# Causal mask of the diagonal tiles: a bias per key in an exponential split at 64 columns, instead of a mask product on TensorE

## The chip, the cores and the metric

The kernel runs on one Trainium2 chip, on all 8 of its NeuronCores. Each core takes one of the 8 batch elements and works alone: there is no traffic between cores. A core has five engines with instruction streams of their own, ordered against each other by semaphores: TensorE (PE; its weight loads are listed as PEld), VectorE (DVE), ScalarE (ACT), GpSimd (POOL) and SyncE (SP), which here only issues transfers. The metric is the device time of the slowest core in microseconds.

## The reference, cut to what matters

Two layers of one block over x (2048 tokens by 1024 per core). In each layer the normalised input is projected once, three token mixers (differential attention, causal pooling, gated MLP) work on parts of the result, and merge gates and an output projection follow. The change is in the attention alone, and there in the mask:

```
mask = key_chunk[None, :] <= q_chunk[:, None]      # chunks of 64 tokens
s = einsum('bhmqd,bhmkd->bhmqk', qb, k) * scale    # scale = 64 ** -0.5 = 0.125
s = where(mask, s, -inf)
p = softmax(s)
a = p[:, :, 0] - lam * p[:, :, 1]
```

There are 4 heads, each with two maps (m = 0, 1) of head dimension 64. A query sees all keys of its own chunk of 64 tokens and of every earlier chunk.

## The kernel before, in words

**Stages.** The front (normalise, transpose, the projections V and GA) is followed, in each layer, by the attention, the pooling mixer, the gated MLP and the merge with the output projection. The order of every engine is written out by hand, and PSUM's 8 banks are passed between the engines by one "full" and one "drained" semaphore for each bank.

**Tiles of the attention.** Scores are computed transposed: keys on the 128 partitions, queries along the free dimension. A tile (`ITEMS`) is one head, one block `qb` of 512 queries and one block `kt` of 128 keys, both maps in one: 160 tiles in a layer. A block of queries needs its `4 * qb` full key tiles and then four diagonal ones, numbered r = 0 to 3, in which only the queries from column `c0 = 128 * r` on are computed: 512, 384, 256 and 128 columns for each map. So a layer has 16 diagonal quadruples (4 heads by 4 blocks), 64 diagonal tiles, and the kernel 32 and 128. In the first 64 columns of a diagonal tile the upper 64 keys (partitions 64 to 127) belong to the chunk after that of the queries, and must not count. In all later columns every key counts.

**Mask before.** On a diagonal tile, PE adds to the two score products (L368) two small ones (L374, 64 columns each) with the constant matrices `MA` and `MB`: they add -30000 to the 64 by 64 corner of each map in PSUM. Then one activation on ACT (L611) writes `PTB` = exp(0.125 * s) for both maps and all columns, up to 128 x 1024 elements.

**Order of the work.** PE goes by pairs of tiles (80 in a layer): scores of pair p + 1 (`scores`, two tiles in banks 0, 1 and 2, 3), then the products of `PTB` with V of pair p (`weighted`, L388, 130 columns each, 16 for two full tiles), then one filler for pair p (`FILLS`): half a unit of the Q and K projection (L335, four products of 512 columns) or four transposes of a finished block (L352). The last ten pairs of a layer have one filler between them. Two waits tie PE to ACT in every pair: the scores of the first tile of pair p + 1 need the banks that the exponential of the first tile of pair p drains, and those of the second tile need the exponential of the second tile of pair p. The products of pair p stand behind both. Pairs are such that a quadruple is always two whole pairs: (r = 0, r = 1) and (r = 2, r = 3).

The semaphores of the banks are passed by the helpers `wait_full` and `drain` on ACT and `open_pair` on PE, which is where "the exponential" releases "the scores". `VPP` is a table of vectors with one value a partition, loaded by SP in the front; `MA` and `MB` are loaded by POOL in the front.

Of the kernel before, what the change touches and what calls it, by code (L numbers as in the profile page):

```python
# [6 lines left out]
F32 = mybir.dt.float32  # L7
BF16 = mybir.dt.bfloat16
AF = mybir.ActivationFunctionType
ALU = mybir.AluOpType  # L10

L = 2
# [7 lines left out]
NPP = 33  # L20
# [90 lines left out]
def build():  # L111
    nc = bass.Bass("TRN2", target_bir_lowering=False)
    M = Mem()

    def din(name, shape):
        return nc.dram_tensor(name, shape, F32, kind="ExternalInput").ap()
# [6 lines left out]
    M.sgu_w_d = din("sgu_wT", [L, 128, 4, 128])  # L123
    M.vec_pp_d = din("vec_pp", [128, L * NPP])
    M.pre_g_d = din("pre_g_rep", [128, L, 1024])
# [6 lines left out]
    M.rcnt_d = din("rcnt", [128, 4, 16])  # L132
    M.mask_a_d = din("mask_a", [128, 128])
    M.mask_b_d = din("mask_b", [128, 64])
    M.y_d = nc.dram_tensor("y", [T, D], F32, kind="ExternalOutput").ap()
    M.x1_d = nc.dram_tensor("x1", [T, D], F32, kind="Internal").ap()

    sb = nc.alloc_sbuf_tensor
# [8 lines left out]
    M.IDENT = sb("IDENT", [128, 128], BF16)  # L147
    M.VPP = sb("VPP", [128, L * NPP], F32)
    M.PW = sb("PW", [128, 4, 128], BF16)
# [11 lines left out]
    M.LAMV = sb("LAMV", [128, L, 4, 64], F32)  # L161
    M.MA = sb("MA", [128, 128], BF16)
    M.MB = sb("MB", [128, 64], BF16)
    M.NHALF = sb("NHALF", [128, 4], F32)
# [25 lines left out]
    sem = nc.alloc_semaphore  # L190
    S = Mem()

    S.vpp, S.rcnt, S.ident, S.mask = sem("vpp_in"), sem("rcnt_in"), sem("ident_in"), sem("mask_in")
    S.xin = [sem(f"x_in{s}") for s in range(NX)]
# [49 lines left out]
def pe_program(nc, M, S, B, last_use):  # L244
    pe = nc.tensor
    PS, HT, RING = M.PS, M.HT, M.RING
# [78 lines left out]
    for l in range(L):  # L325
# [30 lines left out]
        def scores(p):  # L356

            for i in range(2):
                g = 2 * p + i
                h, qb, kt, r = ITEMS[g]  # L360
                c0 = 128 * max(r, 0)
                b0 = 2 * i
                wait_drained(("QK", l, h, 4 + kt // 4))
                wait_drained(("QK", l, h, qb))
                open_pair(("S", l, g), b0)
                for m in range(2):
                    rows = slice(64 * m, 64 * m + 64)
                    ins = pe.matmul(out=PS[:, b0 + m, c0:512], lhsT=M.QK[rows, h % 2, 1, kt * 128:(kt + 1) * 128],  # L368
                                    rhs=M.QK[rows, h % 2, 0, qb * 512 + c0:(qb + 1) * 512],
                                    start=True, stop=(r < 0), skip_group_check=True)  # L370
                if r >= 0:
                    for m in range(2):
                        rows = slice(64 * m, 64 * m + 64)
                        ins = pe.matmul(out=PS[:, b0 + m, c0:c0 + 64], lhsT=M.MA[rows, :], rhs=M.MB[rows, :],  # L374
                                        start=False, stop=True, skip_group_check=True)
                filled(ins, ("S", l, g))
# [15 lines left out]

        if l == 0:
            pe.wait_ge(S.mask, 32)
        for n, (h, u) in enumerate(FIRST_QK):
# [68 lines left out]
        for g in range(4):  # L464
            ins = pe.matmul(out=PS[:, 3, g * 128:(g + 1) * 128], lhsT=M.LNB[:, g * 128:(g + 1) * 128],
                            rhs=M.SW[:, g, :], start=True, stop=True, skip_group_check=True)
        filled(ins, ("MXB", l))
        u = 8
        for t in range(NT):
            pe.wait_ge(S.vnb, 16 * l + t + 1)  # L470
            open_bank(("MX", l, t), t % 4)
            for g in range(4):
                ins = pe.matmul(out=PS[:, t % 4, g * 128:(g + 1) * 128], lhsT=M.VNB[:, t % 2, g * 128:(g + 1) * 128],
                                rhs=M.SW[:, g, :], start=True, stop=True, skip_group_check=True)
# [11 lines left out]
        for hf in range(2):  # L486
            for c in range(8):
                W = weights(l, f"C{hf}_{c}")
                for tbl in range(2):
                    tb = 2 * hf + tbl  # L490
                    for n in range(3):
                        b = rr % 8
# [15 lines left out]
                    for n in range(3):  # L508
                        b = rr % 8
# [40 lines left out]
def act_program(nc, M, S, B):  # L550
    act = nc.scalar
    PS = M.PS

    def wait_full(key):
        b, n = B.at[key]
        act.wait_ge(S.full[b], n)
        return b

    def drain(ins, b):
        ins.then_inc(S.drained[b], 1)  # L560
# [43 lines left out]
    for l in range(L):  # L604
        act.wait_ge(S.lam, 4 * l + 2)
        act.activation(out=M.CS[:, l, 2:4], in_=M.CS[:, l, 0:2], func=AF.Exp).then_inc(S.lam_exp, 1)
        for g, (h, qb, kt, r) in enumerate(ITEMS):

            c0 = 128 * max(r, 0)
            b = wait_full(("S", l, g))  # L610
            drain(act.activation(out=M.PTB[:, g % 4, :, c0:512], in_=PS[:, b - 1:b + 1, c0:512], func=AF.Exp,  # L611
                                 scale=0.125), b)
# [357 lines left out]
def pool_program(nc, M, S, B, last_use):  # L970
# [47 lines left out]
    for t in range(NT):  # L1018
        if t == 2:
            s, n = ring_slot(0, "V")  # L1020
            pool.wait_ge(S.ring[s], n)
            load()
        root_x(0, t)
        if t == 9:
            load()
        if t == 12:
            load()
        if t == 14:
            pool.dma_start(out=M.MA[:], in_=M.mask_a_d).then_inc(S.mask, 16)
            pool.dma_start(out=M.MB[:], in_=M.mask_b_d).then_inc(S.mask, 16)  # L1030
    for l in range(L):
# [137 lines left out]
def _prep_weights(inp):  # L1169
# [22 lines left out]
    sgu_wT = np.ascontiguousarray(np.asarray(inp["sgu_w"], f).transpose(0, 3, 1, 2))  # L1192
    vec = np.zeros((128, L * NPP), f)
    for l in range(L):
# [9 lines left out]

    mask_a, mask_b = np.zeros((128, 128), f), np.zeros((128, 64), f)
    mask_a[0, 64:] = mask_a[64, 64:] = 1.0
    mask_b[0, :] = mask_b[64, :] = -30000.0
    rc = np.zeros((4, 16), f)
    for g in range(4):
# [8 lines left out]
        "ident": np.eye(128, dtype=f), "rcnt": rep(rc),  # L1218
        "mask_a": mask_a, "mask_b": mask_b,
    }  # L1220
# [14 lines left out]
```

## Time and profile before

| | |
|---|---|
| time, two runs | 1517.8 and 1601.49 us, median 1559.64 us |
| profiled execution, its own time | 1519.46 us |
| its span on the slowest core (core 7) | 1518.4 us |
| spans of all cores | 1511.0 to 1518.4 us |
| granted TensorE clock, mean of a core | 0.985 to 0.991 of full |
| PE, ACT busy in the span | 92%, 45% |
| attention of layer 0 and of layer 1 | 106.3 to 298.4 us, 841.8 to 1034.0 us |

The profile is one execution, read on its slowest core. "Busy" of PE is a union of overlapping products, so it says little on how much of a stretch a group of products takes. Idle time is listed with what ended it ("<-"). A row of the timeline gives start and length of a run of equal instructions, and its end is their sum.

### The profile page before, as it was taken

What the parts mean: (1) busy time and instruction counts of PE and PEld (TensorE: products, weight loads), DVE (VectorE), ACT (ScalarE), POOL (GpSimd) and SP (SyncE); (2) the same over time, 40 slices, a digit from 0 to 9 for tenths busy, and PEclk for the clock granted to TensorE, in tenths of its full rate; (3) what the DMA queues carried; (4) which work ended last, traced back from release to release, by engine and by line L of the source; (5) the groups of instructions that cost most, each with busy time, mean ns of one, the idle gap of its engine ahead of it and who ended that gap; (6) DMA issues with size and microseconds to landing.
All of it is one profiled execution on the core that took longest, in us unless ns stands there. A gap on an engine that the chain in (4) does not pass through costs nothing.

```text
span 1518.4 us, 26796 instructions; the slowest of 8 cores (1511.0 to 1518.4 us)
## 1 busy us (share of the span) xinstructions
PE 1395.8 (92%) x8744; PEld 684.0 (45%) x8744; DVE 658.9 (43%) x1384; ACT 681.5 (45%) x958; POOL 468.4 (31%) x524
## 2 busy tenths in 40 slices
PE   1999889899999999899999899989999999989995
PEld 1545455544444444444444455544444444434442
DVE  1535655594243224522281465467534422342224
ACT  2647666645452223522253666675545322222222
POOL 1211121142052335533360111123403333443335
PEclk8999999999999999999999999999999999999998
DMA  8531011104123436753443011101241233585414
GB/s 182 147 64 29 2 29 29 30 11 115 32 35 64 90 56 156 185 101 61 91 158 64 15 30 29 30 2 39 33 113 32 52 75 70 96 234 108 80 29 166
DMA packets 23314, 112.49 MB, mean 74 GB/s; under 512 B 3344, under 2 KB 4112, under 8 KB 16272
## 3 DMA queue, kind: packets, MB, share of 16 engines
q0 software_dynamic: 10224, 65.88, 24.4%
q1 hardware_dynamic: 12816, 44.38, 8.4%
q8 instruction: 78, 1.28, 0.4%
q10 hardware_dynamic: 144, 0.52, 0.2%
q14 instruction: 52, 0.43, 0.1%
HBM read 159.88 MB, written 16.78 MB: 116 GB/s over the span
## 4 chain that ended last, share of the span: by engine, by line
PE 75%; DVE 9%; issue 6%; POOL 4%; ACT 4%; DMA 2%; DVEq 0%; POOLq 0%; ACTq 0%; SPq 0%
PE PS L497 22%; PE PS L284 17%; PE PS L515 11%; PE PS L291 7%; PE PS L335 6%; PE PS L388 5%; PE PS L368 3%; PE PS L531 3%; ACT PTB L611 2%; POOL XR L1109 2%; DVE OT L946 2%; DVE T L810 2%; DVE OUN L814 2%; DVE T L818 1%; DMA RING<-w_in_p 1%
## 5 line engine op out<-in xcount | busy, mean ns | idle before, releaser
L497 PE MATMUL PS<-HT,RING 128*128 128x512 bf16 x1536 | 345.4, 381 | 8.5 <-DVE OT L946 8.5
L611 ACT ACTIVATE PTB<-PS 128x1024 bf16<-128x1024 f32 (+1 forms) x320 | 267.7, 893 | 124.1 <-PE PS L368 81.9
L284 PE MATMUL PS<-HT,RING 128*128 128x512 bf16 x1280 | 290.3, 383 | 0.3 <-issue 0.2
L695 ACT ACTIVATE GT<-PS,VPP 128x512 bf16<-128x512 f32 x192 | 131.5, 687 | 349.2 <-PE PS L497 349.1
L933 DVE TENSOR_TENSOR M<-PS,GT 128x512 f32<-128x512 f32 x192 | 132.7, 692 | 355.8 <-PE PS L515 258.4
L497 PEld LDWEIGHTS PS<-HT,RING 128*128 128x128 bf16 x1536 | 150.7, 98 | 192.0 <-issue 14.0
L284 PEld LDWEIGHTS PS<-HT,RING 128*128 128x128 bf16 x1280 | 125.0, 99 | 147.6 <-issue 6.3
L1090 POOL TENSOR_TENSOR M<-M 128x512 f32<-128x512 f32 x64 | 80.6, 1259 | 262.8 <-DVE M L933 262.8
L388 PE MATMUL PS<-VA,PTB 128*128 128x130 bf16 x2176 | 150.7, 221 | 0.1
L335 PE MATMUL PS<-HT,RING 128*128 128x512 bf16 x512 | 129.0, 379 | 17.8 <-DVE YA L791 10.0
L388 PEld LDWEIGHTS PS<-VA,PTB 128*128 128x128 bf16 x2176 | 123.6, 98 | 38.8 <-issue 36.4
L368 PE MATMUL PS<-QK 64*128 64x512 bf16 (+3 forms) x640 | 99.6, 350 | 23.2 <-ACT PTB L611 22.0
L291 PE MATMUL PS<-RING,HT 128*128 128x512 bf16 x512 | 118.5, 387 | 0.8 <-DMA RING<-w_in_p 0.8
L531 PE MATMUL PS<-RING,MG 128*128 128x512 bf16 x512 | 113.6, 379 | 2.5 <-DVE OT L946 2.4
L1047 POOL TENSOR_SCALAR OR<-OSS 128x4 f32<-128x4 f32 x32 | 6.1, 192 | 322.4 <-DVE T L818 322.4
L1098 POOL TENSOR_TENSOR MG<-M 128x512 bf16<-128x512 f32 x64 | 80.9, 1264 | 64.8 <-DVE M L933 64.8
L786 DVE CAST QK<-PS 128x512 bf16<-128x512 f32 x64 | 44.2, 690 | 99.8 <-PE PS L335 99.7
L531 PEld LDWEIGHTS PS<-RING,MG 128*128 128x128 bf16 x512 | 49.4, 98 | 63.4 <-issue 4.9
L291 PEld LDWEIGHTS PS<-RING,HT 128*128 128x128 bf16 x512 | 50.1, 100 | 58.7 <-issue 4.8
L756 DVE SCALAR_TENSOR_TENSOR XS<-XR,RSX,GREP 128x1024 bf16<-128x1024 f32 x32 | 55.2, 1725 | 46.4 <-POOL RSX L1003 46.4
L797 DVE COPY OS<-PS 128x390 f32<-128x390 f32 (+1 forms) x96 | 46.7, 515 | 65.2 <-PE PS L388 64.7
L368 PEld LDWEIGHTS PS<-QK 64*128 64x128 bf16 x640 | 30.5, 93 | 96.7 <-issue 87.4
(103 smaller groups left out, 1452.5 us busy)
## 6 DMA issues: line engine op xcount, KB each, us to landing
RING<-w_c POOLq DMA_DIRECT2D x32, 1152.0 KB, 9.0
XR<-x SPq DMA_DIRECT2D x48, 512.0 KB, 5.1
RING<-w_in_p POOLq DMA_DIRECT2D x14, 1024.0 KB, 8.1
RING<-w_out_p POOLq DMA_DIRECT2D x8, 1024.0 KB, 8.4
x<-XR SPq DMA_DIRECT2D x16, 512.0 KB, 3.0
y<-XR SPq DMA_DIRECT2D x16, 512.0 KB, 3.0
RING<-w_in_p POOLq DMA_DIRECT2D x8, 512.0 KB, 5.2
GREP<-post_g_rep SPq DMA_DIRECT2D x2, 512.0 KB, 7.5
```

The costliest lines, as they stand in the source:

```text
L284: ins = pe.matmul(out=PS[:, b, :], lhsT=W[:, k, col0:col0 + 128], rhs=HT[:, k, tb * 512:(tb + 1) * 512], start=(k == 0), stop=(k == 7))
L291: ins = pe.matmul(out=PS[:, b, :], lhsT=HT[:, k, t * 128:(t + 1) * 128], rhs=W[:, k, :], start=(k == 0), stop=(k == 7))
L335: ins = pe.matmul(out=PS[:, b, :], lhsT=holder[h][:, k, col0:col0 + 128], rhs=HT[:, k, tb * 512:(tb + 1) * 512], start=(k == 0), stop=(k = ...
L368: ins = pe.matmul(out=PS[:, b0 + m, c0:512], lhsT=M.QK[rows, h % 2, 1, kt * 128:(kt + 1) * 128], rhs=M.QK[rows, h % 2, 0, qb * 512 + c0:(q ...
L388: ins = pe.matmul(out=PS[:, b, c:c + 130], lhsT=M.PTB[:, g % 4, m, j * 128:(j + 1) * 128], rhs=M.VA[:, kt, h, 0:130], start=first, stop=(r ...
L497: ins = pe.matmul(out=PS[:, b, :], lhsT=W[:, (n * 8 + k) * 128:(n * 8 + k + 1) * 128], rhs=HT[:, k, tb * 512:(tb + 1) * 512], start=(k == ...
L515: ins = pe.matmul(out=PS[:, b, :], lhsT=W[:, o:o + 128], rhs=Ys[n][:, k, tb * 512:(tb + 1) * 512], start=(k == 0), stop=(k == 3))
L531: ins = pe.matmul(out=PS[:, b0 + hc, :], lhsT=M.MG[:, k, tl * 128:(tl + 1) * 128], rhs=Wo[hc][:, k, :], start=(k == 0), stop=(k == 7))
L611: drain(act.activation(out=M.PTB[:, g % 4, :, c0:512], in_=PS[:, b - 1:b + 1, c0:512], func=AF.Exp, scale=0.125), b)
L695: drain(act.activation(out=M.GT[:, n, :], in_=PS[:, b, :], func=AF.Sigmoid, bias=pp(l, n * 8 + c)), b)
L933: drain(dve.tensor_tensor(out=(M.M0, M.M1, M.M1)[n][:], in0=PS[:, b, :], in1=M.GT[:, n, :], op=ALU.mult), b)
L1098: pool.tensor_tensor(out=M.MG[:, c, tbl * 512:(tbl + 1) * 512], in0=M.M0[:], in1=M.M1[:], op=ALU.add).then_inc(S.mg, 1)
```

## The change

The mask matrices, their loads and the mask products go. On each diagonal tile ACT instead runs two activations. The first covers the 64 columns from `c0` on of both maps and takes as its bias a column of `VPP` that is 0 on partitions 0 to 63 and -30000 on partitions 64 to 127. The second covers the columns behind them with no bias, and only it releases the bank. Full tiles keep their one activation. `VPP` grows by one column.

```
-                                    start=True, stop=(r < 0), skip_group_check=True)
-                if r >= 0:
-                    for m in range(2):
-                        rows = slice(64 * m, 64 * m + 64)
-                        ins = pe.matmul(out=PS[:, b0 + m, c0:c0 + 64], lhsT=M.MA[rows, :], rhs=M.MB[rows, :],
-                                        start=False, stop=True, skip_group_check=True)
+                                    start=True, stop=True, skip_group_check=True)
...
-        if l == 0:
-            pe.wait_ge(S.mask, 32)
...
             b = wait_full(("S", l, g))
+            if r >= 0:
+                act.activation(out=M.PTB[:, g % 4, :, c0:c0 + 64], in_=PS[:, b - 1:b + 1, c0:c0 + 64], func=AF.Exp,
+                               scale=0.125, bias=M.VPP[:, L * NPP:L * NPP + 1])
+                c0 += 64
             drain(act.activation(out=M.PTB[:, g % 4, :, c0:512], in_=PS[:, b - 1:b + 1, c0:512], func=AF.Exp,
                                  scale=0.125), b)
...
-        if t == 14:
-            pool.dma_start(out=M.MA[:], in_=M.mask_a_d).then_inc(S.mask, 16)
-            pool.dma_start(out=M.MB[:], in_=M.mask_b_d).then_inc(S.mask, 16)
...
-    vec = np.zeros((128, L * NPP), f)
+    vec = np.zeros((128, L * NPP + 1), f)
+    vec[64:, L * NPP] = -30000.0
```

The order of PE at the start of the attention (scores of the first quadruple, r = 0 to 3, and the first products with V), before:

```order
L368 MATMUL PS<-QK 128x512 x2
L374 MATMUL PS<-MB,MA 128x64 x2
L368 MATMUL PS<-QK 128x384 x2
L374 MATMUL PS<-MB,MA 128x64 x2
L368 MATMUL PS<-QK 128x256 x2
L374 MATMUL PS<-MB,MA 128x64 x2
L368 MATMUL PS<-QK 128x128 x2
L374 MATMUL PS<-MB,MA 128x64 x2
L388 MATMUL PS<-VA,PTB 128x130 x14
```

and now:

```order
L364 MATMUL PS<-QK 128x512 x2
L364 MATMUL PS<-QK 128x384 x2
L364 MATMUL PS<-QK 128x256 x2
L364 MATMUL PS<-QK 128x128 x2
```

The scores keep their places and shapes; the eight small products between them are gone, and the products with V follow as before. PE issues 256 products fewer in all.

The order of ACT at the same place (the first quadruple and the two full tiles behind it), with what each instruction waits for, before:

```order
L611 ACTIVATE PTB<-PS 128x1024 [waits bank_full1]
L611 ACTIVATE PTB<-PS 128x2x384 [waits bank_full3]
L611 ACTIVATE PTB<-PS 128x2x256 [waits bank_full1]
L611 ACTIVATE PTB<-PS 128x2x128 [waits bank_full3]
L611 ACTIVATE PTB<-PS 128x1024 [waits bank_full1]
L611 ACTIVATE PTB<-PS 128x1024 [waits bank_full3]
```

and now:

```order
L601 ACTIVATE PTB<-PS,VPP 128x2x64 [waits bank_full1]
L604 ACTIVATE PTB<-PS 128x2x448
L601 ACTIVATE PTB<-PS,VPP 128x2x64 [waits bank_full3]
L604 ACTIVATE PTB<-PS 128x2x320
L601 ACTIVATE PTB<-PS,VPP 128x2x64 [waits bank_full1]
L604 ACTIVATE PTB<-PS 128x2x192
L601 ACTIVATE PTB<-PS,VPP 128x2x64 [waits bank_full3]
L604 ACTIVATE PTB<-PS 128x2x64
L604 ACTIVATE PTB<-PS 128x1024 [waits bank_full1]
L604 ACTIVATE PTB<-PS 128x1024 [waits bank_full3]
```

Each diagonal activation has become two, the first of which waits for the bank and reads `VPP`; the elements in all are the same. ACT issues 128 activations more. DVE and SP keep their order, and POOL issues two transfers fewer.

## Rows read from the trace of the kernel before

**Rows 1.** The page, busy us, share of the span and instructions; the chain
```profile
PE 1395.8 (92%) x8744; PEld 684.0 (45%) x8744; DVE 658.9 (43%) x1384; ACT 681.5 (45%) x958; POOL 468.4 (31%) x524
...
PE 75%; DVE 9%; issue 6%; POOL 4%; ACT 4%; DMA 2%; DVEq 0%; POOLq 0%; ACTq 0%; SPq 0%
```

**Rows 2.** Attention of layer 0: length, busy us of PE, PEld, DVE, ACT, POOL, clock
```profile
106.30:298.40 192.10, 170.09 (x1821) 99.13 (x1821) 103.90 (x348) 133.86 (x160) 35.98 (x49) 1.00 0.12 24
```

**Rows 3.** Groups by shape: busy us, mean ns of one | idle before
```profile
L695 ACT ACTIVATE GT<-PS,VPP 128x512 bf16<-128x512 f32 x192 | 131.5, 687 | 349.2 <-PE PS L497 349.1
...
L374 PE MATMUL PS<-MB,MA 64*128 64x64 bf16 x256 | 24.6, 189 | 0.0
...
L641 ACT ACTIVATE YB<-PS 128x512 bf16<-128x512 f32 x32 | 18.9, 597 | 27.7 <-PE PS L284 27.7
...
L611 ACT ACTIVATE PTB<-PS 128x256 bf16<-128x256 f32 x32 | 12.2, 380 | 0.7 <-PE PS L374 0.3
...
L368 PE MATMUL PS<-QK 64*128 64x128 bf16 x64 | 7.3, 219 | 5.9 <-ACT PTB L611 5.2 <-issue 0.5
```

**Rows 4.** Waits: who waited for whom, us in total, times, longest
```profile
ACT PTB L611 <- PE PS L368: 81.9, 74, 2.0
...
PE PS L368 <- ACT PTB L611: 22.0, 50, 1.2
```

**Rows 5.** Timeline of PE and ACT, a pair of full tiles without mask
```profile
110.83 0.61 PE L368 MATMUL PS<-QK 64*128 64x512 bf16 x4
...
111.32 1.02 ACT L611 ACTIVATE PTB<-PS 128x1024 bf16<-128x1024 f32 x1 [1.73 <-PE PS L368]
...
111.37 0.23 PE L388 MATMUL PS<-VA,PTB 128*128 128x130 bf16 x1
```

**Rows 6.** Timeline of PE and ACT, one quadruple with its masks
```profile
115.71 0.39 PE L368 MATMUL PS<-QK 64*128 64x512 bf16 x2
...
116.23 1.02 ACT L611 ACTIVATE PTB<-PS 128x1024 bf16<-128x1024 f32 x1 [1.12 <-PE PS L374]
...
116.25 1.08 PE L388 MATMUL PS<-VA,PTB 128*128 128x130 bf16 x16
...
118.13 0.28 PE L368 MATMUL PS<-QK 64*128 64x256 bf16 x2
...
118.46 0.34 PE L388 MATMUL PS<-VA,PTB 128*128 128x130 bf16 x3
```

**Rows 7.** Timeline of ACT, two activations back to back, without and with a bias column
```profile
128.83 1.94 ACT L611 ACTIVATE PTB<-PS 128x1024 bf16<-128x1024 f32 x2 [1.94 <-PE PS L368]
...
305.14 1.09 ACT L641 ACTIVATE YB<-PS 128x512 bf16<-128x512 f32 x2
...
459.91 1.27 ACT L695 ACTIVATE GT<-PS,VPP 128x512 bf16<-128x512 f32 x2
```

**Rows 8.** Timeline, exponential of r = 1, then scores of r = 3: no slack
```profile
132.19 0.80 ACT L611 ACTIVATE PTB<-PS 128x768 bf16<-128x768 f32 x1
...
133.24 0.23 PE L368 MATMUL PS<-QK 64*128 64x128 bf16 x2 [0.38 <-ACT PTB L611]
```

**Rows 9.** The same two, where there is slack
```profile
117.15 0.80 ACT L611 ACTIVATE PTB<-PS 128x768 bf16<-128x768 f32 x1
...
118.28 0.22 PE L368 MATMUL PS<-QK 64*128 64x128 bf16 x2
...
150.67 0.83 ACT L611 ACTIVATE PTB<-PS 128x768 bf16<-128x768 f32 x1
...
152.45 0.22 PE L368 MATMUL PS<-QK 64*128 64x128 bf16 x2
...
166.10 0.80 ACT L611 ACTIVATE PTB<-PS 128x768 bf16<-128x768 f32 x1
...
167.42 0.23 PE L368 MATMUL PS<-QK 64*128 64x128 bf16 x2
```

More of the change, by code:

```diff
@@ L123, in build @@
     M.sgu_w_d = din("sgu_wT", [L, 128, 4, 128])
-    M.vec_pp_d = din("vec_pp", [128, L * NPP])
+    M.vec_pp_d = din("vec_pp", [128, L * NPP + 1])
     M.pre_g_d = din("pre_g_rep", [128, L, 1024])
@@ L132, in build @@
     M.rcnt_d = din("rcnt", [128, 4, 16])
-    M.mask_a_d = din("mask_a", [128, 128])
-    M.mask_b_d = din("mask_b", [128, 64])
     M.y_d = nc.dram_tensor("y", [T, D], F32, kind="ExternalOutput").ap()
@@ L147, in build @@
     M.IDENT = sb("IDENT", [128, 128], BF16)
-    M.VPP = sb("VPP", [128, L * NPP], F32)
+    M.VPP = sb("VPP", [128, L * NPP + 1], F32)
     M.PW = sb("PW", [128, 4, 128], BF16)
@@ L161, in build @@
     M.LAMV = sb("LAMV", [128, L, 4, 64], F32)
-    M.MA = sb("MA", [128, 128], BF16)
-    M.MB = sb("MB", [128, 64], BF16)
     M.NHALF = sb("NHALF", [128, 4], F32)
@@ L191, in build @@
     S = Mem()
-    S.vpp, S.rcnt, S.ident, S.mask = sem("vpp_in"), sem("rcnt_in"), sem("ident_in"), sem("mask_in")
+    S.vpp, S.rcnt, S.ident = sem("vpp_in"), sem("rcnt_in"), sem("ident_in")
     S.xin = [sem(f"x_in{s}") for s in range(NX)]
@@ L1203, in _prep_weights @@
     lam = np.stack([np.asarray(inp[k], f) for k in ("lambda_q1", "lambda_k1", "lambda_q2", "lambda_k2")], axis=1)
-    mask_a, mask_b = np.zeros((128, 128), f), np.zeros((128, 64), f)
-    mask_a[0, 64:] = mask_a[64, 64:] = 1.0
-    mask_b[0, :] = mask_b[64, :] = -30000.0
     rc = np.zeros((4, 16), f)
@@ L1218, in _prep_weights @@
         "ident": np.eye(128, dtype=f), "rcnt": rep(rc),
-        "mask_a": mask_a, "mask_b": mask_b,
     }
```

## The prediction, made before the changed kernel was run

> **What bounds the kernel now.** I read the page's busy times first. PE is busy 1395.8 of 1518.4 us and ACT 681.5, and the chain that ended last runs 75% through PE and 4% through ACT [rows 1]. The change touches only the attention, so the share that counts is that of its stretch. Layer 0's takes 192.10 us, in which PE is busy 170.09 us, at a granted clock of 1.00 (the 2.4 GHz level), and ACT 133.86 us [rows 2]; layer 1's looks the same, 192.2 us long. So ACT has 58 us of idle time a layer, and over the kernel 81.9 us of its idle time end with score products of PE [rows 4]. PE is ahead of ACT nowhere for long, but it does wait for the exponential: 50 times, 22.0 us in all [rows 4]. What a longer exponential costs is decided at these waits. The average load of ACT does not tell it.
>
> Of the 22.0 us, 5.2 us stand before the scores of tiles r = 3 [rows 3]. These scores wait for the exponential of r = 1, one tile pair back, because both use banks 2 and 3. The timeline shows the mechanism: the exponential of r = 1 starts at 132.19 and lasts 0.80, so it ends at 132.99; the scores of r = 3 start at 133.24 [rows 8]. From the end of an exponential to the start of what it releases is thus 0.25 us. Where the scores start later than that, the difference is slack.
>
> **Removed: the mask products.** The page gives them 24.6 us busy, 256 of them [rows 3], but that is not what they hold up: they overlap their neighbours. From the first score of a pair of full tiles to its first product with V there are 0.54 us (110.83 to 111.37) [rows 5], of which four products of 512 columns, two at a time on the two halves of the rows, stream 2 x 0.213 = 0.427 (512 columns at 2.4 GHz), and 0.113 are fixed. For the pair r = 0, 1 of 1024 - 128 = 896 columns this gives 0.373 + 0.113 = 0.49; the row shows 0.54 (115.71 to 116.25), so its four mask products cost 0.05 us. For r = 2, 3 it gives 0.160 + 0.113 = 0.27; the row shows 0.33 (118.13 to 118.46), so 0.06 [rows 6]. I take 0.055 us a pair: 64 pairs, 3.5 us, if PE is the bound everywhere. Part of it also shortens the way through ACT: from the first score to the start of its exponential it is 0.49 us without a mask (110.83 to 111.32) and 0.52 with one (115.71 to 116.23) [rows 5, 6], 0.03 us, and the mask between the scores of r = 3 and the next products is another 0.03.
>
> The Trainium skill, TensorE: Matmul & The Clock Gate, section Back-to-back issue gap, puts a floor of about 25 ns under the distance of two starts however few the columns. An estimate by it would be 4 x 0.025 = 0.10 us a pair and 6.4 us in all, not 3.5; the forecast would come out about 1.5 to 3 us lower. The rows above speak for half of it, since products on different halves of the rows run side by side.
>
> **Added: 128 activations.** The elements stay the same, so each costs its fixed part and what the bias column adds. Two activations of 1024 elements take 1.94 us, the length of one being 1.02: start to start 0.92. Two of 512 take 1.09 with 0.60 of one: 0.49 [rows 3, 5, 7]. The slope is 0.43 / 512 = 0.84 ns an element, and 0.49 - 0.43 = 0.06 us is fixed. With a bias column one of 512 takes 0.687 instead of 0.597, and two take 1.27: 0.58 start to start, so 0.09 more both ways [rows 3, 7]. So a diagonal tile costs ACT 0.06 + 0.09 = 0.15 us more, a pair 0.30, and all 128 tiles 19.2 us.
> Bounds: if the column cost nothing here, 0.06 a tile (a pair 0.12). If the short activation shows its whole length, 0.380 of a 256-element one [rows 3], less 128 x 0.84 ns = 0.107, plus 0.09 = 0.36, less the 0.107 that the second one saves, 0.25 a tile (a pair 0.50). I take 0.15, since the back-to-back rows are the nearest.
>
> The Trainium skill, ScalarE: Activation LUTs, section What ACT_TABLE_LOAD costs, agrees in the column (about 93 ns) and puts the fixed part of overlapped activations at 186 - 93 = 93 ns; by its 0.19 a tile the sum below would be about 1.5 us more, an estimate. Rows 7 show 0.06, and they decide.
>
> **What of it reaches PE.** There are 32 diagonal quadruples. In each, the wait that can bite is that of the r = 3 scores on the exponential of r = 1, which now ends two splits later. I compared the two in the timeline for all of them.
> - No slack in 18: in each layer the first pair (0), then pairs 10, 20, 30 and so on to 70, and the last quadruple (78). Eight a layer show up as waits, 5.2 us together [rows 3]; the ninth is the last, whose wait of 0.15 is listed under "issue" [rows 3], since its scores too start 0.25 behind the exponential. These are places where the filler is a short transpose or missing, or where the products behind are those of a small pair. There the way goes through ACT: + 0.30 - 0.03 - 0.03 = + 0.24 us each, 4.3 us.
> - Slack 0.08 in two (117.95 to 118.28 less 0.25) [rows 9], pair 4 of each layer: 0.24 - 0.08 = + 0.16 each, 0.3 us.
> - Slack 0.27 (166.90 to 167.42) [rows 9] to 0.43 in six, pairs 24, 44 and 64: between - 0.03 and the full gain of two pairs, - 0.11; together - 0.4 us.
> - Slack 0.57 to 0.71 in six, pairs 18, 38 and 58 (151.50 to 152.45 is 0.70) [rows 9]: hidden behind products and filler, so - 0.11 each, - 0.7 us.
> The exponentials of r = 2 and 3 are followed by 1.73 us of idle ACT in the first quadruple [rows 5]; their splits stay hidden as long as full pairs and fillers follow. If that cover went, they would cost another 0.30 a quadruple. At the very end of the attention the same 0.30 is already counted with pair 78. What is late behind a delayed r = 3 score are the products with V, the copy of the output by DVE and the norm on POOL; they move along with PE and collect nothing.
> POOL's two issues and PE's wait for the masks are in the front, which goes on loading and projecting without them: nothing. One column more of `VPP`: nothing, ACT waits for the whole table once before the attention in both kernels.
>
> **Sum.** 4.3 + 0.3 - 0.4 - 0.7 = + 3.5 us on the profiled execution's own 1519.46: **1523 us**. That execution lies at the lower of the two runs shown (1517.8); their median of 1559.64 has a run of 1601.49 in it, and the forecast is for an execution like the profiled one. With 0.12 a pair the 18 give 18 x 0.06 = 1.1 and the other 14 up to - 1.5: 1519. With 0.50 a pair: 18 x 0.44 = 7.9, 0.7 from the two, 0.6 from the six, - 0.7: + 8.5, 1528.
>
> **Rivals.**
> - *The splits do not overlap.* If an activation with a bias column starts only when the one before has written, and the next one likewise, each diagonal tile loses the overlap of 0.10 (1.02 - 0.92) on top of 0.25: 0.35, a pair 0.70. Then 18 x 0.64 = 11.5, 2 x 0.56, about 1.8 from the six with middling slack and nothing from the last six: + 14.5, 1534. Against it: in rows 7 activations with columns overlap each other; for it: no row shows them in turn with ones without a column and with so few elements.
> - *ACT becomes the bound of every diagonal pair*: the one that ends on the other side. The added time would reach PE in all 128 tiles, as PE without masks also asks earlier. Price 19.2 - 3.5 = + 15.7 (1535) at 0.15 a tile, and 0.35 x 128 - 3.5 = + 41 (1561) at the price of the rival above. It passes 2% (30.4 us) from 0.265 us a tile on. Against it: the 58 us of idle ACT a layer, and the slack in 14 quadruples and in all r = 2, 3 pairs.
> - *The masks' whole busy time is on the path*: 24.6 instead of 3.5 us come off, 1523 - 21 = 1502. For it only the page's group; the timelines of rows 5 and 6 speak against.
> - *Everything added is hidden*: the 3.5 us gain alone, 1516. The 5.2 us of waits before r = 3 speak against.
>
> **How the numbers follow.** Forecast (1519 to 1528) 0.76, no overlap 0.11, bound everywhere 0.05, masks' busy time 0.03, all hidden 0.05. The two runs and the profile lie within 2 us where undisturbed; I allow 2 to 4 us for such differences. The range 1514 to 1534 holds the forecast, the fully hidden case and the no-overlap case; the rest is left out. About 2% is what a measurement of this kernel tells from no change. Slower by more: most of "bound everywhere" at its high price and a little for what I don't see, 0.04. Faster by more (below 1489) is beyond even the masks' whole busy time: 0.01. Within 2%: 0.95.
>
> **What would show each step.** The mask group is gone and the distance from the first score of a diagonal pair to its first product with V falls from 0.54 to 0.49 and from 0.33 to 0.27. The short activations last about 0.36 us, and each diagonal tile takes 0.15 more of ACT; ACT's busy time in the attention grows by some 20 us over both layers. PE's idle time before the r = 3 scores grows from 5.2 to about 11 us (18 and a few more waits, 0.3 longer), other waits stay. Each attention stretch is 1 to 3 us longer. Wrong would be: no overlap in the splits, waits of PE before the scores of the full pair behind r = 3, a stretch outside the attention that changes by more than 2 us, or a clock below 1.00 in the attention.

## The result, and the profile after

The changed kernel takes 1521.65 us (median of 19 runs) against 1518.03 us for the kernel before (18 runs). Some executions of either kernel (4 of the 19, 5 of the 18, the 1601.49 us above among them) run up to 15% longer with a lower granted clock on one die or both, and every comparison below is of the others, whose medians are 1521.43 and 1517.80 us. Their ratio is 1.0024, with a 95% interval of 1.0016 to 1.0032: 3.6 us slower, between 2.4 and 4.9. Within 2% that is "the same", but it is clear of noise, and it is slower.

The page of the changed kernel: busy us, share of the span and instructions, then the chain.

```profile
PE 1387.1 (91%) x8338; PEld 681.6 (45%) x8488; DVE 658.7 (43%) x1384; ACT 698.7 (46%) x1086; POOL 467.1 (31%) x522
...
PE 76%; DVE 8%; issue 6%; ACT 5%; POOL 4%; DMA 2%; DVEq 0%; POOLq 0%; ACTq 0%; SPq 0%
```

Against [rows 1], ACT has 128 instructions and 17.2 us of work more, PE 256 weight loads less (some records of products are missing in this trace, so its 8338 is no count). ACT's share of the chain went from 4 to 5%.

The groups of the attention by shape, with busy us, mean ns of one and the idle time before them:

```profile
L601 ACT ACTIVATE PTB<-PS,VPP 128x128 bf16<-128x128 f32 x128 | 47.5, 371 | 32.2 <-PE PS L364 32.1
L604 ACT ACTIVATE PTB<-PS 128x896 bf16<-128x896 f32 x32 | 29.1, 910 | 0.0
...
L364 PE MATMUL PS<-QK 64*128 64x128 bf16 x64 | 7.4, 219 | 10.6 <-ACT PTB L604 9.9
```

The short activation with the bias column lasts 371 ns. PE's wait before the r = 3 scores has grown from 5.2 us [rows 3] to 9.9 us, where about 11 was predicted. The waits of the whole program, who waited for whom, say the same: 22.0 us in 50 times [rows 4] became

```profile
PE PS L364 <- ACT PTB L604: 26.7, 51, 1.4
```

Pair 10 of layer 0, of which [rows 8] shows the exponential of r = 1 and the scores it releases, is now on the timeline of ACT and PE:

```profile
132.07 0.37 ACT L601 ACTIVATE PTB<-PS,VPP 128x128 bf16<-128x128 f32 x1 [0.48 <-PE PS L364]
132.34 0.91 ACT L604 ACTIVATE PTB<-PS 128x896 bf16<-128x896 f32 x1
133.14 0.37 ACT L601 ACTIVATE PTB<-PS,VPP 128x128 bf16<-128x128 f32 x1
133.38 0.71 ACT L604 ACTIVATE PTB<-PS 128x640 bf16<-128x640 f32 x1
...
134.35 0.23 PE L364 MATMUL PS<-QK 64*128 64x128 bf16 x2 [0.57 <-ACT PTB L604]
```

From the start of the first activation to the end of the fourth there are 2.02 us (132.07 to 134.09), where before there were 1.72 (131.27 to 132.99): 0.30 more for the pair. The scores still start 0.25 or 0.26 us after the last end.

**Length of the attention.** I measure a stretch from the first score product to the end of the last product with V. For layer 1, on the slowest core of each kernel, the first and last rows on the timeline are, before,

```profile
841.82 0.39 PE L368 MATMUL PS<-QK 64*128 64x512 bf16 x2
...
1032.42 1.31 PE L388 MATMUL PS<-VA,PTB 128*128 128x130 bf16 x20
```

and after

```profile
841.68 0.39 PE L364 MATMUL PS<-QK 64*128 64x512 bf16 x2
...
1033.39 1.31 PE L379 MATMUL PS<-VA,PTB 128*128 128x130 bf16 x20
```

That is 191.91 and 193.02 us. Read on all 8 cores of these two kernels, the stretch of a layer repeats to about 0.1 us wherever PE's clock stays at 1.00, which makes it a far finer measure than the time of a run. It gives 191.87 and 191.93 us before (layers 0 and 1), 192.95 and 193.03 after: **+ 1.1 us a layer, 2.2 in all**, not the 3.5 that the prediction summed.

**The clock.** The other part is in layer 0. There, 5 of the 8 cores took 194.3 to 194.6 us, where the other three took 192.9; before it was 2 of 8 (193.5 against 191.87). The granted clock tells why. The core of the profile, from its first pair on (length, busy us of PE, PEld, DVE, ACT, POOL, clock):

```profile
106.00:108.00 2.00, 0.29 (x4) 0.12 (x2) 0.54 (x3) 2.00 (x5) 0.00 (x0) 1.00 0.00 0
108.00:109.00 1.00, 0.78 (x12) 0.70 (x13) 0.00 (x0) 1.00 (x4) 0.00 (x0) 1.00 0.00 0
109.00:110.00 1.00, 1.00 (x10) 0.72 (x8) 0.56 (x1) 0.09 (x1) 0.00 (x0) 0.52 0.00 0
110.00:111.00 1.00, 1.00 (x4) 0.15 (x1) 0.00 (x0) 0.00 (x0) 0.00 (x0) 0.50 0.00 0
111.00:112.00 1.00, 1.00 (x5) 0.13 (x4) 0.00 (x0) 0.03 (x1) 0.00 (x0) 0.50 0.00 0
```

PE stood nearly still from 106 to 108 us, waiting for the first exponentials. The row of 108 to 109 still has clock 1.00; in the next three it is at the 1.2 GHz level, though PE is busy throughout. In these two kernels the stretch of a core with such a fall is 1.3 to 1.7 us longer than that of one without. The Trainium skill, TensorE: Matmul & The Clock Gate, Part 1, lists an idle state at 1.2 GHz and a busy one at 2.4 GHz; the trace agrees on the two levels, with 0.50 and 1.00 in these rows.

**Outside the attention** nothing moved on the mean of the 8 cores: from the start to the first score product 103.7 us before and 103.6 after, between the two stretches 542.3 and 541.9, behind the second 484.7 and 485.0. A single core differs from another there by up to 6 us in either kernel.

### The profile page after: what moved, and what is told of

It is laid out like the page before. It is cut to its first block, busy times and chain, and to the rows that moved or that the text cites. A ratio compares the mean times of both kernels' runs of the same rounds, so it can differ in the third digit from the quotient of the medians.

```text
span 1521.3 us, 26259 instructions; the slowest of 8 cores (1512.0 to 1521.3 us)
## 1 busy us (share of the span) xinstructions
PE 1387.1 (91%) x8338; PEld 681.6 (45%) x8488; DVE 658.7 (43%) x1384; ACT 698.7 (46%) x1086; POOL 467.1 (31%) x522
## 4 chain that ended last, share of the span: by engine, by line
PE 76%; DVE 8%; issue 6%; ACT 5%; POOL 4%; DMA 2%; DVEq 0%; POOLq 0%; ACTq 0%; SPq 0%
PE PS L486 22%; PE PS L280 17%; PE PS L504 11%; PE PS L287 7%; PE PS L331 6%; PE PS L379 5%; PE PS L364 3%; ACT PTB L604 3%; PE PS L520 3%; POOL XR L1099 2%; DVE OT L939 2%; DVE T L803 1%; DVE OUN L807 1%; DVE T L811 1%; DMA RING<-w_in_p 1%
## 5 line engine op out<-in xcount | busy, mean ns | idle before, releaser
L486 PE MATMUL PS<-HT,RING 128*128 128x512 bf16 x1505 | 345.4, 384 | 8.4 <-DVE OT L939 6.8
L604 ACT ACTIVATE PTB<-PS 128x1024 bf16<-128x1024 f32 (+2 forms) x320 | 261.3, 853 | 77.9 <-PE PS L364 77.6
L280 PE MATMUL PS<-HT,RING 128*128 128x512 bf16 x1250 | 287.6, 383 | 2.3 <-issue 0.8
L331 PE MATMUL PS<-HT,RING 128*128 128x512 bf16 x463 | 120.7, 381 | 20.6 <-DVE YA L784 11.4
```

The source lines that it names most:

```text
L280: ins = pe.matmul(out=PS[:, b, :], lhsT=W[:, k, col0:col0 + 128], rhs=HT[:, k, tb * 512:(tb + 1) * 512], start=(k == 0), stop=(k == 7))
L331: ins = pe.matmul(out=PS[:, b, :], lhsT=holder[h][:, k, col0:col0 + 128], rhs=HT[:, k, tb * 512:(tb + 1) * 512], start=(k == 0), stop=(k = ...
L486: ins = pe.matmul(out=PS[:, b, :], lhsT=W[:, (n * 8 + k) * 128:(n * 8 + k + 1) * 128], rhs=HT[:, k, tb * 512:(tb + 1) * 512], start=(k == ...
```

## The experiments

All lengths are of stretches on cores without such a fall, layer 0 / layer 1. Times are ratios to the kernel before, with their 95% interval. e5, e9 and e12 are told below, as their stretches hold other work.

| kernel | stretch, us | against before | ratio |
|---|---|---|---|
| before | 191.87 / 191.93 | | 1 |
| changed | 192.95 / 193.03 | + 1.1 / + 1.1 | 1.0024 (1.0016 to 1.0032) |
| e1, products off | 190.9 / 190.95 | - 1.0 / - 1.0 | 1.0001 (0.9990 to 1.0012) |
| e2, split on top | 193.93 / 194.09 | + 2.1 / + 2.2 | 1.0049 (1.0032 to 1.0066) |
| e3, no column | 191.65 / 191.82 | - 0.2 / - 0.1 | 1.0001 (0.9990 to 1.0011) |
| e4, corner in two | 195.95 / 195.77 | + 4.1 / + 3.8 | 1.0050 (1.0035 to 1.0065) |
| e13, only at 20, 40, 60 | 191.73 / 191.75 | - 0.1 / - 0.2 | 1.0001 (0.9989 to 1.0013) |
| e14, only at 30, 50, 70 | 192.66 / 192.75 | + 0.8 / + 0.8 | 1.0013 (1.0003 to 1.0024) |
| e10, mixed | 191.45 / 191.11 | - 0.4 / - 0.8 | (below) |
| e7, changed, late squares | 188.95 / 189.17 | - 2.9 / - 2.8 | 0.9959 (0.9945 to 0.9974) |
| e8, before, late squares | 188.00 / 188.10 | - 3.9 / - 3.8 | 0.9950 (0.9933 to 0.9967) |

The theory to be tested (A): the split costs 0.15 us of ACT a diagonal tile and shows only at quadruples without slack, the mask products cost 0.05 a pair, and, as the traces of before and after show pair by pair, the cost at pairs 20, 40 and 60 comes back within two pairs, where PE waits for DVE. Rival C: nothing comes back. The other rivals are named where they stand.

### e1: the mask products alone

```
-                if r >= 0:
-                    for m in range(2):
-                        rows = slice(64 * m, 64 * m + 64)
-                        ins = pe.matmul(out=PS[:, b0 + m, c0:c0 + 64], lhsT=M.MA[rows, :], rhs=M.MB[rows, :],
-                                        start=False, stop=True, skip_group_check=True)
```

> The kernel before with its mask products left out and nothing in their place, so the mask is missing. It prices the products alone. Theory A (they cost 0.055 us a pair of diagonal tiles where PE is the bound and 0.03 less where the exponential is, and pairs 20, 40 and 60 of a layer give their gain away at a later wait of PE for DVE): each attention stretch, on cores without a fall of the granted clock, is 1.0 to 1.4 us shorter than 191.9 us; the kernel 2 to 3 us faster. Rival B (their whole busy time lies on the path): 12 us shorter a stretch, 24 us in all.

The stretches are 1.0 us shorter, at the lower edge of what theory A gives. The rival with 24.6 us falls: a group's busy time was twelve times what its absence is worth. The time of the kernel, that of its slowest core, did not get measurably shorter (ratio 1.0001, from 1.5 us faster to 1.8 us slower), although two stretches shorter by 1.0 us should take 2.0 us off. The mean of the 8 cores did, by 1.8 us (see "What stays open").

### e2: the split alone

```
+            if r >= 0:
+                act.activation(out=M.PTB[:, g % 4, :, c0:c0 + 64], in_=PS[:, b - 1:b + 1, c0:c0 + 64], func=AF.Exp,
+                               scale=0.125, bias=M.VPP[:, L * NPP:L * NPP + 1])
+                c0 += 64
```

> The kernel before, mask products kept, with the split activation and its bias column added. It prices the split alone. Theory A (0.15 us a diagonal tile, shown at the waits of pairs 0, 10, 30, 50, 70 and 78, partly of 4, 24 and 44, and given back at pairs 20, 40 and 60 behind DVE): each undisturbed attention stretch 2.0 to 2.2 us longer, the kernel 4 to 5 us slower. Rival C (nothing is given back; the split costs as in the prediction's count): 2.9 to 3.1 us a stretch, 6 us and more. Theory D (a longer first wait of PE makes its clock fall): more of the 8 cores than the 2 of the kernel before show a granted clock of 0.5 in the first 10 us of layer 0's attention.

2.1 and 2.2 us a stretch: theory A's number, and not the 2.9 to 3.1 of rival C. With e1 it adds up: + 2.1 - 1.0 = + 1.1, the changed kernel. The first and the last row of layer 1, on the slowest core:

```profile
842.18 0.39 PE L368 MATMUL PS<-QK 64*128 64x512 bf16 x2
...
1034.97 1.31 PE L388 MATMUL PS<-VA,PTB 128*128 128x130 bf16 x20
```

The time of the kernel rose by more, 7.4 us (4.9 to 10). Six of 8 cores had the fall of the clock in layer 0, as theory D expects.

### e3: the bias column alone

```
                 act.activation(out=M.PTB[:, g % 4, :, c0:c0 + 64], in_=PS[:, b - 1:b + 1, c0:c0 + 64], func=AF.Exp,
-                               scale=0.125, bias=M.VPP[:, L * NPP:L * NPP + 1])
+                               scale=0.125)
```

> The changed kernel with the bias column left out of the first activation of each diagonal tile, so the mask is missing; the split stays. It prices the column. Theory A (0.06 us of fixed time a split, 0.09 for the column): the short activations last 0.28 instead of 0.37 us, each attention stretch is 191.4 to 191.7 us against 193.0 of the changed kernel and 191.9 of the one before. Rival E (the column is free when activations run back to back, the whole 0.15 is the second instruction): the short ones get shorter but a stretch stays at 193.0.

The short activations last 282 ns instead of 371. Without the column, the split in place of the products costs nothing: 191.65 and 191.82, slightly above the expected range in layer 1. So of the split's 2.1 us a layer 1.2 to 1.3 are the column's, and rival E falls. The second instruction is not free: the other 0.8 to 0.9 us are its own, but the 1.0 us of the removed products pays for that. The column is what tips the balance.

### e4: one more split

```
-                act.activation(out=M.PTB[:, g % 4, :, c0:c0 + 64], in_=PS[:, b - 1:b + 1, c0:c0 + 64], func=AF.Exp,
-                               scale=0.125, bias=M.VPP[:, L * NPP:L * NPP + 1])
+                for cc in (c0, c0 + 32):
+                    act.activation(out=M.PTB[:, g % 4, :, cc:cc + 32], in_=PS[:, b - 1:b + 1, cc:cc + 32], func=AF.Exp,
+                                   scale=0.125, bias=M.VPP[:, L * NPP:L * NPP + 1])
```

> The changed kernel with the 64 masked columns themselves in two activations of 32 columns, both with the bias column: one more split, another 0.15 us a diagonal tile, 0.30 a pair. Theory A (pairs 20, 40 and 60 give it back behind DVE, 18, 38 and 58 still hide it in their slack of 0.35, the other ten quadruples of a layer have none left): each undisturbed attention stretch 2.8 to 3.0 us longer than 193.0. Rival C (nothing given back): 3.7 to 3.9 us longer. Rival F (ACT now bounds each diagonal pair): 16 x 0.6 = 9.6 us longer. Theory D on the clock: with a still longer first wait at least as many cores as the 5 of the changed kernel show the fall in layer 0.

3.0 and 2.7 us longer than the changed kernel, against 2.8 to 3.0 of theory A (layer 1 is just below), 3.7 to 3.9 of C and 9.6 of F. ACT does not bound every diagonal pair even at twice the dose. On the clock the expectation failed: PE's first wait was longer still, but only 3 cores had the fall in layer 0 (and 2 in layer 1).

### e13 and e14: the same dose at two kinds of places

```
+def by_bias(g):
+    r = ITEMS[g][3]
+    first = g // 2 - (1 if r >= 2 else 0)
+    return r >= 0 and first in (20, 40, 60)        # e14: (30, 50, 70)
...
-                if r >= 0:
+                if r >= 0 and not by_bias(g):
```

(and the split activation where `by_bias` holds.)

> The kernel before with the change made in three quadruples of a layer alone, those of pairs 20, 40 and 60, which have no slack at the exponential of r = 1 but stand before a wait of PE for DVE. Theory A (the cost is given back at that wait): each stretch stays at 191.9, plus or minus 0.15 us. Rival C (nothing is given back): 0.7 to 0.9 us longer.

> The same dose at pairs 30, 50 and 70, which have no slack and no such wait behind them. Both theories: 0.7 to 0.8 us longer than 191.9 a stretch. If it stays at 191.9, the cost at quadruples without slack is not what makes the changed kernel slower.

This is the sharpest pair. At 20, 40 and 60 the change costs nothing and even gains 0.15 us a layer; at 30, 50 and 70 it costs 0.8 us a layer, 0.27 a quadruple. Both kinds have no slack at the exponential of r = 1. The waits of the first of them (line, waited for, us in all, times, longest),

```profile
PE PS L341 <- DVE QK L796: 6.0, 6, 1.0
```

and of the second,

```profile
PE PS L341 <- DVE QK L796: 7.9, 6, 1.4
```

show where it goes. Six times, at pairs 21, 41 and 61 of both layers, a projection filler of PE waits for bank 7, which DVE empties only after it has combined the finished block and summed its squares. Where the split made PE late, that wait got shorter by 0.32 us each (7.9 to 6.0), because DVE's work started before the delay.

The changed kernel shows the same. I read it on core 7, whose trace has all records; that of the slowest core lacks 150 products, and a missing one makes a wait look longer. The six waits, before and after:

```profile
PE PS L335 <- DVE QK L786: 7.9, 6, 1.4
```

```profile
PE PS L331 <- DVE QK L779: 5.8, 6, 1.0
```

And one of the six in time, in layer 1: DVE starts to combine the block (RECIPROCAL), PE runs the r = 3 scores of pair 21, DVE empties bank 7 (CAST), PE's filler starts. Before:

```profile
891.83 0.20 DVE L807 RECIPROCAL RS<-OS 128x8 f32<-128x8 f32 x1
...
892.39 0.23 PE L368 MATMUL PS<-QK 64*128 64x128 bf16 x2 [0.22 <-ACT PTB L611]
...
895.96 0.68 DVE L786 CAST QK<-PS 128x512 bf16<-128x512 f32 x1
...
896.78 1.02 PE L335 MATMUL PS<-HT,RING 128*128 128x512 bf16 x4 [1.36 <-DVE QK L786]
```

and after, on core 7:

```profile
891.96 0.20 DVE L800 RECIPROCAL RS<-OS 128x8 f32<-128x8 f32 x1
...
892.93 0.23 PE L364 MATMUL PS<-QK 64*128 64x128 bf16 x2 [0.60 <-ACT PTB L604]
...
896.08 0.68 DVE L779 CAST QK<-PS 128x512 bf16<-128x512 f32 x1
...
896.91 1.02 PE L331 MATMUL PS<-HT,RING 128*128 128x512 bf16 x4 [0.94 <-DVE QK L779]
```

The scores start 0.56 us behind the RECIPROCAL before and 0.97 after, 0.41 later; the filler starts 4.95 us behind it in both. The wait gives back the whole delay.

### e7 and e8: DVE's work out of the way

```
             stepped()
+
+        def o_squares(n):
             for j in range(4):
                 dve.scalar_tensor_tensor(out=M.T1[:, j, :], in0=M.OUN[:, n % 2, j, :], scalar=1.0, in1=M.OUN[:, n % 2, j, :],
                                          op0=ALU.mult, op1=ALU.mult, accum_out=M.OSS[:, n % 2, j:j + 1]).then_inc(S.oss, 1)
...
+            if late:
+                o_squares(late.pop())
             if r == 2:
                 combine(h, qb)
+                late.append(4 * h + qb)
+        o_squares(late.pop())
```

> The changed kernel with the four sums of squares of each finished block moved on DVE behind the outputs of the next pair (0.94 us of work that stood before PE's bank 7 came free). Theory A (PE waits for DVE 7 times a layer, about 1.2 us each, and pairs 20, 40 and 60 hid behind 3 of these): the waits fall to about 0.3 us, each stretch is 4 to 6 us shorter than 193.0; and as that cover is gone, the distance to the same edit on the kernel before grows from 1.1 to 1.6 to 2.0 us a layer. Rival C (nothing was hidden there): the distance stays 1.1 us.

> The kernel before with the same move of the sums of squares. Theory A: each attention stretch 4.5 to 6.5 us shorter than 191.9, the kernel 9 to 12 us faster (0.6 to 0.8%). Rival H (the norm on POOL, which starts with these sums, then comes too late for the transposes): waits of PE before the transposes of a block take the gain back.

The edit is worth 3.9 us a stretch and 7.6 us a run on the kernel before, less than the 4.5 to 6.5 and 9 to 12 us expected, and 4.0 and 3.9 us a stretch on the changed kernel, at the lower edge of 4 to 6. The waits of PE in the kernel before with the edit tell why:

```profile
PE PS L352 <- DVE QK L786: 6.0, 6, 1.0
PE PS L335 <- DVE YA L791: 3.6, 8, 0.5
PE PS L335 <- DVE QK L786: 3.1, 6, 0.6
```

The two waits of the fillers fell from 17.9 to 6.7 us in all, but the transposes now wait for DVE 6.0 us, where they waited 2.7: half of what rival H described, on another engine. As a test of theory A the pair is inconclusive. The distance between the two is 0.95 and 1.07 us, not 1.6 to 2.0; but the cover was not gone either, since 0.5 us of wait was left at the same places and a new one stood behind them. e13 and e14 settle what this pair was meant to.

### e5: the first pair earlier

```
         for n, (h, u) in enumerate(FIRST_QK):
+            if n == 2:
+                scores(0)
             qk_unit(h, u, 4 + n)
...
-        scores(0)
```

> The changed kernel with the scores of the first pair of each layer issued after two of the four first projection units of Q and K, not after all four. PE then has two units (16 products of 512 columns, 3.4 us) to do while the first two exponentials run (2.02 us). Theory A: the waits of 1.36 and 0.57 us before the scores of pair 1 go, each attention stretch, measured from the first score to the last product less the 3.4 us that now lie inside it, is 1.9 us shorter, and the kernel 4 us faster than the changed one. Theory D (the clock falls in layer 0's first pair because PE stood still there): no core shows a granted clock below 1.00 between the first score and pair 3; with it, another 1.4 us on cores that had it. Rival G (the fall has to do with the start of the attention, whatever PE waits for): some cores still show it.

Time 1517.76 us, ratio 0.9997 (0.9987 to 1.0008), so about 4 us faster than the changed kernel. The stretch less 3.4 us is 190.9, as expected. But the sum of the expectation left something out: the first score product of layer 0 on its slowest core reads

```profile
102.54 0.57 PE L364 MATMUL PS<-QK 64*128 64x512 bf16 x4 [1.35 <-DVE QK L780]
```

The scores now wait 1.35 us for DVE to copy the projections that they need, just before the stretch begins. From the first of the 32 projection products to the last product with V it is 199.2 to 199.4 us against 200.0 of the changed kernel: a net gain of 0.7 us a layer, not 1.9. The clock did what theory D said. Two cores of the changed kernel and two of this one, in the same 15 us:

```profile
core 4: us, PE busy (x) PEld busy (x) DVE busy (x) ACT busy (x) POOL busy (x), PEclk, DMA share, GB/s
99.00:114.00 15.00, 12.96 (x71) 5.52 (x70) 4.65 (x10) 6.87 (x13) 0.53 (x1) 0.89 0.22 36
...
core 5: us, PE busy (x) PEld busy (x) DVE busy (x) ACT busy (x) POOL busy (x), PEclk, DMA share, GB/s
99.00:114.00 15.00, 12.70 (x84) 5.89 (x84) 6.48 (x18) 6.99 (x12) 0.00 (x0) 0.89 0.12 25
```

```profile
core 4: us, PE busy (x) PEld busy (x) DVE busy (x) ACT busy (x) POOL busy (x), PEclk, DMA share, GB/s
99.00:114.00 15.00, 13.35 (x109) 6.71 (x109) 8.05 (x27) 9.19 (x17) 1.15 (x2) 1.00 0.09 19
...
core 5: us, PE busy (x) PEld busy (x) DVE busy (x) ACT busy (x) POOL busy (x), PEclk, DMA share, GB/s
99.00:114.00 15.00, 13.26 (x102) 6.37 (x100) 7.97 (x24) 7.96 (x16) 0.00 (x0) 1.00 0.21 36
```

All 8 cores of e5 read 1.00 there, 3 of 8 did in the changed kernel: rival G falls.

### e9, e10 and e12: versions meant to be faster

> The kernel before, mask products kept, with both edits: early scores of the first pair and late sums of squares. Theory A: the gains add, 9 to 12 us from the sums and 3 us from the first pair (waits of 1.18 and 0.39 us, twice), so 12 to 15 us faster than before (ratio 0.990 to 0.992).

1510.68 us, ratio 0.9950 (0.9932 to 0.9967): no faster than e8 with its 1510.61. The early scores add 0.1 to 0.5 us a layer here, for the reason read in e5, and the expectation of 12 to 15 us was wrong by nearly a half.

> The kernel before with the change made only where the trace shows slack: the split and bias for r = 2 and 3 of all quadruples but those of pairs 70 and 78, and for r = 0 and 1 in pairs 18, 24, 38, 44, 58 and 64; mask products elsewhere. Theory A (a mask product pair gained is 0.05 us where the exponential has slack): each undisturbed attention stretch 0.5 to 1.1 us shorter than 191.9. Rival I (any split delays PE somewhere): not shorter than 191.9.

```
+    if r >= 2:
+        return first not in (70, 78)
+    return first in (18, 38, 58, 24, 44, 64)
```

0.4 and 0.8 us a stretch shorter than before, the first just short of the expected 0.5. So the change itself gains where its activation has slack: rival I falls. In the time of the kernel it does not show: only two of its four runs can be compared, 1518.75 and 1519.24 us, too few for a ratio and no faster than before.

> The mixed mask of the run above together with the early scores of the first pair and the late sums of squares: the version meant to beat both kernels. Theory A: 0.5 to 1.0 us a stretch below the same two edits with mask products everywhere (189.6 in layer 0, 189.8 to 190.1 in layer 1, measured), so 188.8 to 189.3, and a time of 1508.5 to 1510.5 us, ratio 0.993 to 0.995 to the kernel before. Rival I: no gain over mask products everywhere, 1510.7 us.

The mixed mask with both edits: 188.95 us in each layer, against 189.63 and 189.8 to 190.1 of e9. 1510.50 us, ratio 0.9950 (0.9935 to 0.9965). It beats both kernels, by 8 and 11 us, but e8 and e9 do so just as well within the interval. Nearly all of the gain is that of the late squares.

## Why the prediction was right or wrong, point by point

The predicted time was 1523 us, 3.5 us above the profiled execution of before; measured were 1521.65 and a difference of 3.6 us. That the two differences agree is luck: the sum missed in two steps, of opposite sign. The step that failed is a term of the sum: PE's waits for DVE were taken to stay as they are, and they gave back 2.1 us. The other, the clock and what it does to the slowest core, was left out of the sum.

- **The mask products' price: right within its error.** 0.055 us a pair was predicted; the distance from the first score to the first product with V fell from 0.54 to 0.49 (116.36 to 116.85) at pair 4. For r = 2, 3 the predicted fall from 0.33 to 0.27 can't be seen at the same quadruple of the changed kernel, where the r = 3 scores now wait for the exponential (118.72 to 119.29, 0.57); e1, without that wait, has 0.28. e1 gives 1.0 us a layer. The 24.6 us of busy time were rightly set aside.
- **The price of a split on ACT: right.** 0.30 us a pair was predicted and 0.30 read (2.02 against 1.72). Of a tile's 0.15, the column was to be 0.09, and e3 gives 371 - 282 = 89 ns. The short activation was to last 0.36 and lasts 0.371. The Trainium skill, ScalarE: Activation LUTs, section What ACT_TABLE_LOAD costs, would have the next activation start 0.280 + 0.107 - 0.093 = 0.29 us after the start of such a short one, an estimate; the trace shows 0.27 (132.07 to 132.34) and 0.24 (133.14 to 133.38). ACT's busy time in a stretch rose from 133.9 to 142.7, 17.7 us over both layers; "some 20" was said.
- **Which quadruples have slack: right in the main.** I compare the time from the first score of a quadruple to the first score of the pair behind it, on cores at full clock. Through those without slack it grew by 0.23 to 0.36 us (0.24 predicted), through pair 4 by 0.15 and 0.19 (0.16), and it fell at 18 and 58 by 0.07 to 0.16 (0.11). Pair 38 fell by 0.11 in layer 1 and stayed in layer 0, and pair 24 rose by 0.13 and 0.03 where nothing or a small gain was predicted.
- **"They move along with PE and collect nothing", and "other waits stay": wrong, the step that mis-sized the sum.** Behind a late r = 3 score stands DVE, and at pairs 20, 40 and 60 it doesn't move along: its combination of the block before starts ahead of the delay, and PE's filler waits for its end. PE's six waits there fell from 7.9 to 5.8 us. The waits that give this away stood in the trace of before (PE for DVE, 7.9 us, 6 times); I didn't follow what they hang on. The account of both layers, in us, on cores at full clock (the last group is read to the first score of the pair behind the filler):

| quadruples | predicted | measured |
|---|---|---|
| 12 without slack (pairs 0, 10, 30, 50, 70, 78) | + 2.9 | + 3.1 |
| 2 with little (4) | + 0.3 | + 0.3 |
| 6 with middling slack (24, 44, 64) | - 0.4 | - 0.2 |
| 6 with large slack (18, 38, 58) | - 0.7 | - 0.6 |
| 6 without slack before a wait for DVE (20, 40, 60) | + 1.4 | - 0.4 |
| sum | + 3.5 | + 2.3 |

The last group alone is 1.8 us below its price; the others together are 0.6 above theirs. From the lengths of the stretches the sum is 2.2.

- **The clock: missed.** "A clock below 1.00 in the attention" was named as what would make the prediction wrong, and it was there: on 5 of 8 cores, and in the kernel before on 2, which a look at all cores would have shown. It was read on core 7 alone.
- **The rivals.** The one without overlap (1534), the one with ACT as the bound everywhere (1535 to 1561) and the one with the masks' busy time (1502) all fell. "All hidden" (1516) fell too.

**What stays open.** The attention accounts for 2.2 of 3.6 us (2.4 to 4.9). The time of a run is that of its slowest core, and the mean of its 8 cores' spans is steadier: over 40 executions of the kernel before it is 1514.4 us, over 16 of the changed one 1516.8, + 2.4. The 2.2 us and three more cores with a fall of some 1.5 us (0.6 us on the mean) make 2.8, so the mean nearly closes. The rest, some 1 us, lies in how far the slowest core stands above the mean, 2.7 us before and 3.7 after. In both profiles the slowest cores are those with the lowest mean clock (0.985 before, 0.982 after), but why these are further off is not shown.

The mean also settles most of what the times left unclear. Us against the kernel before of the same series (stretches of e5 and e9 read from the first of the 32 projection products):

| | e1 | e2 | e3 | e4 | e5 | e7 | e8 | e9 | e13 | e14 |
|---|---|---|---|---|---|---|---|---|---|---|
| mean of the 8 cores | - 1.8 | + 6.4 | - 0.1 | + 7.1 | - 0.3 | - 6.2 | - 7.7 | - 9.1 | + 0.1 | + 1.2 |
| its two stretches | - 2.0 | + 4.2 | - 0.3 | + 7.9 | + 0.7 | - 5.7 | - 7.7 | - 8.4 | - 0.3 | + 1.6 |

So e1 is faster and e9 is 1.4 us better than e8, as their stretches say. The others agree within 1 us, but for e2: it is 2.2 above its stretches, with three executions, and its four more falls explain 0.8 of that.

**The falls of the clock.** In layer 0's first pair I counted 38 falls on 88 cores over the 11 kernels whose PE stands still there (2 to 6 of 8 in each), and none on the 24 cores of e5, e9 and e12, where it doesn't. So at this place the clock fell only behind the standstill. That is not enough to make it fall: 50 of the 88 cores stood still and kept the clock, and in layer 1, where PE waits just as long (1.36 and 0.57 us in the changed kernel), only 9 of 88 fell. What decides is open. Whether the 0.3 us more of standstill make a fall likelier is not shown either: e2 had 6, the changed kernel 5, but e4 with the longest wait had 3, and one profile a kernel is too few. Other falls, at the changes of stage around 400, 450, 615, 1140, 1190 and 1345 us, differ from core to core and kernel to kernel, and were not tested.

## What to carry to other kernels

A group's busy time on TensorE is not what its absence is worth (24.6 us against 2.0 here); read the distance between its neighbours, with it and without. On a pipeline in which two engines wait for each other in turn, price an edit wait by wait: where is slack, and, where there is none, which later wait hangs on something that started before the delay and takes it back. And look at all cores before speaking of the clock, since the time of the kernel is that of the worst; the mean of all cores' spans is the finer number for a small edit.

## What the runs showed of the hardware

- An activation with a bias of one value a partition costs ScalarE some 0.09 us more than one without, also at 128 elements a partition (371 against 282 ns). It is paid back to back too: up to the third pair the changed kernel falls 0.24 to 0.28 us behind the one before, e3 0.10, for two such tiles. It is 1.2 to 1.3 us a layer here (e3 against the changed kernel).
- TensorE's clock fell to the 1.2 GHz level behind a near standstill (0.29 us busy from 106 to 108), when it was already busy again, and this cost 0.8 to 1.8 us, mostly about 1.5. The same code met the fall on some cores and not on others: 38 of 88 cores in layer 0, 9 of 88 in layer 1, and none of 24 where the standstill was filled with products.
- A stretch without such a fall repeats to about 0.1 us between the cores of most kernels here (0.4 at worst, in e9 and e12). Differences of 0.2 us could be read there, where the intervals of the times reach 1.2 to 2.6 us to either side.
